# Reordered first stage, deeper attention loops and a moved gate extraction in a two-block transformer kernel

**Profiler page.** One profiled execution on the slowest core, in us unless ns is written; L12 is line 12 of the kernel. 1 busy time (PEld: TensorE's weight loads), 2 busy tenths in 40 slices (PEclk: granted clock), 3 DMA queues, 4 the chain that ended last, 5 costly groups with the idle time before them and its releaser, 6 DMA issues.

```text
span 1270.2 us, 18260 instructions
## 1 busy us (share of the span) xinstructions
PE 1169.2 (92%) x7080; PEld 1007.9 (79%) x7080; DVE 843.0 (66%) x882; ACT 585.1 (46%) x838; POOL 242.9 (19%) x167
## 2 busy tenths in 40 slices
PE   4899999799999998989989999998988889999997
PEld 1587657679999786889879999886766777999986
DVE  3574866578896968796775665858958758444434
ACT  5432454356665446433464442336534526544433
POOL 1004500103665402010002222200202000222300
PEclk8999999799999998999999997998999988999999
DMA  9675820037876886956447885974957303565550
GB/s 354 258 267 189 331 100 9 1 101 232 283 277 233 316 313 214 329 187 247 160 140 259 297 276 212 352 260 147 318 191 272 117 1 100 171 194 179 185 198 35
DMA packets 124384, 263.69 MB, mean 208 GB/s; under 512 B 8314, under 2 KB 76482, under 8 KB 114082
## 3 DMA queue, kind: packets, MB, share of 16 engines
q1 hardware_dynamic: 121265, 252.46, 56.9%
q0 software_dynamic: 2768, 8.28, 2.4%
q10 hardware_dynamic: 288, 2.10, 0.5%
HBM read 261.76 MB, written 1.05 MB: 207 GB/s over the span
## 4 chain that ended last, share of the span: by engine, by line
PE 70%; DVE 16%; issue 6%; ACT 5%; DMA 2%; POOL 0%; DVEq 0%; SPq 0%; ACTq 0%; POOLq 0%
PE ps L1616 19%; PE ps L1618 19%; PE ps L1617 19%; DVE wl L553 3%; DVE acc L565 2%; ACT wh L1165 2%; DVE x L702 1%; PE ps L1698 1%; PE ps L1870 1%; PE ps L1641 1%; PE ps L1886 1%; PE ps L1856 1%; PE ps L1742 1%; DVE xn L700 1%; DVE hraw L679 1%
## 5 line engine op out<-in xcount | busy, mean ns | idle before, releaser
L553 DVE TENSOR_TENSOR wl<-raw,wh 128x2048 fp32r<-128x2048 f32 (+1 forms) x154 | 354.6, 2303 | 279.5 <-ACT wh L1165 279.2
L1165 ACT ACTIVATE wh<-raw 128x2048 fp32r<-128x2048 f32 (+1 forms) x154 | 291.7, 1894 | 374.5 <-PE ps L1618 368.2
L1616 PE MATMUL ps<-hh,wh 128*128 128x256 f32 (+1 forms) x1192 | 342.5, 287 | 14.6 <-DVE wl L553 7.9
L1617 PE MATMUL ps<-hl,wh 128*128 128x256 f32 (+1 forms) x1192 | 340.0, 285 | 0.0
L1618 PE MATMUL ps<-hh,wl 128*128 128x256 f32 (+1 forms) x1192 | 339.8, 285 | 0.0
L1616 PEld LDWEIGHTS ps<-hh,wh 128*128 128x128 f32 (+1 forms) x1192 | 229.5, 193 | 18.5 <-DVE hl L685 5.5
L1617 PEld LDWEIGHTS ps<-hl,wh 128*128 128x128 f32 (+1 forms) x1192 | 229.7, 193 | 0.2
L1618 PEld LDWEIGHTS ps<-hh,wl 128*128 128x128 f32 (+1 forms) x1192 | 229.2, 192 | 0.2
L2300 POOL TENSOR_TENSOR gl<-hid,gh 128x256 f32 (+1 forms) x66 | 101.6, 1540 | 339.1 <-ACT gh L1470 339.1
L565 DVE SCALAR_TENSOR_TENSOR acc<-au,cs,acc 128x2048 f32<-128x2048 f32 x56 | 139.6, 2492 | 17.8 <-DMA acc<-in_ada_b_dram 13.9
L1616 PE MATMUL ps<-wh,hh 128*128 128x512 f32 (+1 forms) x352 | 139.3, 396 | 12.0 <-DVE wl L553 4.0
(11 more groups left out here) (315 smaller groups left out, 1481.8 us busy)
## 6 DMA issues: line engine op xcount, KB each, us to landing
au<-in_ada_w_dram SPq DMA_DIRECT2D x48, 1024.0 KB, 6.9
raw<-in_ffn_w_gu_dram SPq DMA_DIRECT2D x88, 512.0 KB, 4.7
raw<-in_w_up_dram SPq DMA_DIRECT2D x44, 512.0 KB, 4.8
raw<-in_ffn_w_down_dram SPq DMA_DIRECT2D x44, 512.0 KB, 4.3
au<-in_w_ada_dram SPq DMA_DIRECT2D x16, 1024.0 KB, 6.4
raw<-in_a_w_in_dram SPq DMA_DIRECT2D x32, 512.0 KB, 5.0
raw<-in_w_down_dram SPq DMA_DIRECT2D x22, 512.0 KB, 5.3
raw<-in_w_in_dram SPq DMA_DIRECT2D x16, 512.0 KB, 4.6
```

The source lines that it names most:

```text
L553: nc.vector.tensor_tensor(wl[:, s % 2, 0:n], raw[:, u % RAW, 0:n], wh[:, s % 2, 0:n].bitcast(F32), ALU.subtract).then_inc(lo_done, 1)
L1165: nc.scalar.activation(wh[:, s % 2, 0:n], raw[:, u % RAW, 0:n], ACT.Copy).then_inc(hi_done, 1)
L1616: nc.tensor.matmul(to, lh, rh, start=start, stop=False, skip_group_check=True)
L1617: nc.tensor.matmul(to, lh, rl, start=False, stop=False, skip_group_check=True)
```

**Timings so far.**

| what | before |
|---|---|
| time, median of 3 runs (range) | 1273.74 us (1271.39 to 1276.08) |
| profiled execution: own time; span | 1271.98 us; 1270.2 us |
| TensorE busy | 1169.2 us, 92% |
| VectorE busy | 843.0 us, 66% |
| ScalarE busy | 585.1 us, 46% |
| GpSimd busy | 242.9 us, 19% |
| mean granted TensorE clock | 0.962 |
| DMA in the first of 40 slices of the span (31.75 us) | 354 GB/s |
| chain that ended last | TensorE 70%, VectorE 16%, issue 6%, ScalarE 5%, DMA 2% |

**Computes.**

```python
mod = jax.nn.silu(c) @ w_ada[l] + b_ada[l]              # mod_c: the same with c_ctx
sh1, sc1, gt1, sh2, sc2, gt2 = jnp.split(mod[:, None, :], 6, axis=-1)
h = modulate(rmsnorm(x, g_norm1[l]), sh1, sc1)          # h * (1 + scale) + shift
hc = modulate(rmsnorm(ctx, g_norm1[l]), shc1, scc1)
...
x_new = x + gt1 * o
x_new = x_new + gt2 * conv_ffn(modulate(rmsnorm(x_new, g_norm2[l]), sh2, sc2), ...)

# FoX, for each block of 128 queries
logits = jnp.einsum('bhqd,bhkd->bhqk', qi, k).astype(jnp.float32) * scale
logits = logits + di[..., :, None] - dcum[..., None, :]
logits = jnp.where(kpos[None, :] <= qpos[:, None], logits, -jnp.inf)
p = jax.nn.softmax(logits, axis=-1)
return jnp.einsum('bhqk,bhkd->bhqd', p.astype(v.dtype), v)
```

**Patch.** It has four parts. First stage: the loads stand in a new order on one queue, without waits between them; the chunks are summed in the order 0, 1, 3, 2, 4, 5, 6, 7; chunk 7 is split too, in halves; the four quarters of the sum are copied by ScalarE, each as soon as it is complete. Attention: scores are two steps ahead, in four banks for MLA and up to six for FoX; transposed probabilities are copied by VectorE in even steps and by ScalarE in odd ones; the two fp32 mask products of FoX become one fp32r product, and half of the FoX output is normalised inside the loop. Boundaries (three of them): the gate products stand between the turns of row 0 and row 1, and VectorE copies the gate last. The square root of row 1 gets its first Identity earlier, in all boundaries.

```diff
-SPLIT = (1, 2, 4, 5)
+CHUNK_ORDER = (0, 1, 3, 2, 4, 5, 6, 7)
+SPLIT = (1, 2, 4, 5, 7)
+SPLIT_SLOT = (0, 1, 0, 1, 1)
...
+        SCORE_BANKS = (4, 5, 2, 3)
+        FOX_BANKS = (4, 5, 1, 3, 4, 5, 1, 3, 4, 5, 4, 5, 0, 2, 4, 5)
...
-            dve.wait_ge(mod1_used, 8)
-            for q in range(2):
-                nc.vector.tensor_copy(m1[0:4, q * HALF:(q + 1) * HALF], ps[0:4, q, :]).then_inc(m1_ready, 1)
...
                 normalise(r, 0, whole)
-                if group is not None:
-                    extract_gate(group)
                 normalise(r, 1, halves)
                 evac_low(n, hl, hh, (0, 1))
                 take(then)
                 evac_low(n, hl, hh, (2, 3))
+                if group is not None:
+                    extract_gate(group)
...
+            fox_max(0)
+            fox_max(1)
+            for h in range(FH):
+                if h + 2 < FH:
+                    fox_max(h + 2)
+                if h % 2 == 0:
+                    dve.wait_ge(fp_turned, h + 1)
...
+                    nc.vector.tensor_copy(prob_ft[:, 0, :], ps[:, 6, 0:384]).then_inc(fpt_ready, 1)
+                if h == 8:
+                    fox_half(0)
+            fox_half(1)
...
-            act.wait_ge(mod1_used, 8)
-            for q in range(2, 4):
+            for q in range(4):
+                act.wait_ge(m1_sum, q + 1)
                 nc.scalar.activation(m1[0:4, q * HALF:(q + 1) * HALF], ps[0:4, q, :], ACT.Copy).then_inc(m1_act, 1)
...
+                if t == 1 and i == 0:
+                    c = R_AT[r]
+                    act.wait_ge(sq_done, SQ_BASE[r] + 2)
+                    nc.scalar.activation(rt[:, c + 2:c + 3], ss[:, c + 1:c + 2], ACT.Identity, scale=1.0 / D,
+                                         bias=eps[:, :]).then_inc(beta_ready, 1)
...
+                if h % 2 == 0 and h >= 2:
+                    fox_copy(h - 1)
+            fox_copy(FH - 1)
...
-            def extract_then_turn(g, n):
-
-                extract(g)
+            def extract_and_turn(g, n, x_base):
+
+                extract_columns(g)
+                turn(n, xn, (0,))
+                pe.wait_ge(x_ready, x_base + 3)
+                extract_gate(g)
+                turn(n, xn, (1,))
                 pe.wait_ge(ex_taken, EX_BASE[g] + 1)
-                turn(n, xn)
-                pe.wait_ge(ex_taken, EX_BASE[g + 1])
...
-                nc.tensor.matmul(ps[:, bank, 0:P], ident, neg, start=False, stop=True, skip_group_check=True)
                 nc.tensor.matmul(ps[:, bank, P:3 * P], qt_f[:, h, P:2 * P], kt_f[:, h, :], start=False, stop=False,
                                  skip_group_check=True)
-                nc.tensor.matmul(ps[:, bank, 2 * P:3 * P], ident, neg, start=False, stop=True,
+                own = ps[:, bank, :].rearrange("p (a c) -> p a c", a=2)[:, :, 0:P]
+                nc.tensor.matmul(own, ident_r[:, :], bcast(neg_r[:, :], 1, 2), start=False, stop=True,
                                  skip_group_check=True).then_inc(fs_done, 1)
...
-            for k in range(2):
-                act.dma_start(mod1_w[k], ada[0][0][k * P:(k + 1) * P, :]).then_inc(au_loaded[k], 16)
...
+            send_rows(0, 0, FIRST_ROWS)
+            sp.dma_start(con[:, 0:P], a["shape_consts"][:, 0:P]).then_inc(in_ident, 16)
+            for k in range(3):
+                send_chunk(k)
+            send_rows(0, FIRST_ROWS, len(VEC_TILES[0]))
+            for t in (1, 2):
+                send_rows(t, 0, len(VEC_TILES[t]))
+            send_chunk(3)
             sp.dma_start(cx[:, :, :], a["ctx"][0].rearrange("(t p) d -> p t d", p=P)).then_inc(in_ctx, 16)
-            sp.wait_ge(chunk_sem(0), 16)
-            send_chunk(2)
-            sp.wait_ge(chunk_sem(1), 16)
-            send_chunk(3)
-            sp.wait_ge(in_ctx, 16)
+            send_chunk(4)
+            send_chunk(5)
             sp.dma_start(x[:, :, :], a["x"][0].rearrange("(t p) d -> p t d", p=P)).then_inc(in_x, 16)
...
             send_chunk(6)
-            sp.wait_ge(chunk_sem(4), 16)
             send_chunk(7)
...
+            for u in range(RAW):
+                send(u)
```

More of the change, by code:

```diff
@@ L39 @@
 HALF = 512
-CONST_PARTS = [("ident", 128), ("ones", 128), ("tri", 128), ("neg", 128), ("pick", 512), ("cos_r", 128),
+CONST_PARTS = [("ident", 128), ("ones", 128), ("tri", 128), ("neg", 128), ("cos_r", 128),
                ("sin_r", 128), ("cos_m", 32), ("sin_m", 32), ("diff", 512)]
@@ L148 @@
 EXTRACT_AFTER = {7: 1, 103: 7}
-EX_BANKS = {1: (6, 7, 0), 2: (6, 4, 5), 3: (0, 0, 0), 4: (4, 2, 3), 5: (6, 4, 5), 6: (0, 0, 0), 7: (7, 7, 7),
-            8: (5, 6, 7), 9: (6, 4, 5)}
+EX_BANKS = {1: (6, 7, 0), 2: (4, 2, 3), 3: (0, 0, 0), 4: (4, 2, 3), 5: (4, 2, 3), 6: (0, 0, 0), 7: (7, 7, 7),
+            8: (5, 6, 7), 9: (4, 2, 3)}
 TURN_BANKS = [(4, 5, 6, 7), (1, 2, 3, 0), (4, 5, 6, 7), (0, 1, 6, 7), (0, 1, 6, 7), (0, 1, 6, 7), (4, 5, 6, 7),
@@ L225, in build @@
         vrow = junk[:, 0:3 * P].rearrange("p (t c) -> p t c", t=3)
+        ident_r = sb("ident_r", [P, P], F32R)
+        neg_r = sb("neg_r", [P, P], F32R)
         KB = 1024
@@ L331, in columns, with fox_bank @@
             return col[:, at:at + n]
+        SCORE_BANKS = (4, 5, 2, 3)
+        FOX_BANKS = (4, 5, 1, 3, 4, 5, 1, 3, 4, 5, 4, 5, 0, 2, 4, 5)
+        def fox_bank(h):
+            return FOX_BANKS[h]
         def bcast(ap, at, n):
@@ L373, in build @@
         mod1_ready = sem("mod1_ready")
-        m1_ready = sem("m1_ready")
         m1_act = sem("m1_act")
+        m1_sum = sem("m1_sum")
         m1_turned = sem("m1_turned")
@@ L416, in build @@
         pt_ready = sem("pt_ready")
+        pt_act = sem("pt_act")
         pv_done = sem("pv_done")
@@ L465, in build @@
         fpt_ready = sem("fpt_ready")
+        fpt_act = sem("fpt_act")
+        neg_ready = sem("neg_ready")
+        fo_first = sem("fo_first")
         fpv_done = sem("fpv_done")
@@ L721, in _, with mod1_low @@
                                     cs4[:, :, 0:2].bitcast(F32), ALU.subtract).then_inc(cs_low, 1)
[L723 to L727, removed]
+            def mod1_low(i, cc=slice(0, UNIT), done=0):
+                dve.wait_ge(m_hi, i + 1 + done)
+                nc.vector.tensor_tensor(wl[:, SPLIT_SLOT[i], cc], mod1_w[SPLIT[i]][:, cc],
+                                        wh[:, SPLIT_SLOT[i], cc].bitcast(F32), ALU.subtract).then_inc(m_lo, 1)
             mod1_low(0)
+            mod1_low(1)
             dve.wait_ge(cols_turned, 3)
@@ L740, in _ @@
                     .then_inc(xnc_ready, 1)
-            mod1_low(1)
+            mod1_low(2)
+            mod1_low(3)
             for t in range(NT):
                 normalise(R_X, t, whole)
-            mod1_low(2)
-            mod1_low(3)
-            dve.wait_ge(mod1_used, 8)
-            for q in range(2):
-                nc.vector.tensor_copy(m1[0:4, q * HALF:(q + 1) * HALF], ps[0:4, q, :]).then_inc(m1_ready, 1)
+            mod1_low(4, slice(0, D))
+            mod1_low(4, slice(D, UNIT), 1)
+            take(0)
             dve.wait_ge(m1_turned, 1)
@@ L760, in _ @@
             dve.wait_ge(mod1_ready, 1)
-            take(0)
             evac_low(N_CTX, cl, ch, (0, 1))
@@ L824, in head_max @@
                 dve.wait_ge(score, it + 1)
-                nc.vector.tensor_reduce(nmax[:, it:it + 1], ps[:, 4 + it % 2, :], AX.X, ALU.max,
+                nc.vector.tensor_reduce(nmax[:, it:it + 1], ps[:, SCORE_BANKS[it % 4], :], AX.X, ALU.max,
                                         negate=True).then_inc(max_ready, 1)
             head_max(0)
+            head_max(1)
             for it in range(2 * MLA_H):
[L830 to L835, removed]
+                if it + 2 < 2 * MLA_H:
+                    head_max(it + 2)
+                if it % 2 == 0:
+                    dve.wait_ge(p_turned, it + 1)
+                    if it >= 2:
+                        dve.wait_ge(pv_done, it - 1)
+                    nc.vector.tensor_copy(prob_t[:, 0, :], ps[:, 6, :]).then_inc(pt_ready, 1)
             dve.wait_ge(p_ready, 2 * MLA_H)
@@ L1116, in fox_max, with fox_half @@
                 dve.wait_ge(fs_done, h + 1)
-                nc.vector.tensor_reduce(nmax[:, 2 * h:2 * h + 1], ps[:, 4 + h % 2, 0:P], AX.X, ALU.max, negate=True)
-                nc.vector.tensor_reduce(nmax[:, 2 * h + 1:2 * h + 2], ps[:, 4 + h % 2, P:3 * P], AX.X, ALU.max,
+                bank = fox_bank(h)
+                nc.vector.tensor_reduce(nmax[:, 2 * h:2 * h + 1], ps[:, bank, 0:P], AX.X, ALU.max, negate=True)
+                nc.vector.tensor_reduce(nmax[:, 2 * h + 1:2 * h + 2], ps[:, bank, P:3 * P], AX.X, ALU.max,
                                         negate=True).then_inc(fm_ready, 1)
[L1121 to L1134, removed]
+            def fox_half(half):
+                dve.wait_ge(fp_ready, 16 * (half + 1))
+                link(nc.vector.reciprocal(prec[:, 16 * half:16 * half + 16], psumr[:, 16 * half:16 * half + 16]))
+                dve.wait_ge(fpv_done, 8 * (half + 1))
```

(180 more changed lines are left out.)

12 lines of the change are left out of this document (removed).

**Effect.** Run time went down by 0.63%.

The changed kernel takes 1263.64 us (median of 12 runs, 1260.84 to 1272.21), the kernel before 1271.45 us in the same session (12 runs, 1267.0 to 1276.08). The ratio is 0.9937 with a 95% interval of 0.9919 to 0.9955: 8 us, or 0.6%, faster. The forecast was 14.5 us.

A forecast was written before the change was run, and what follows sets the result against it. TensorE was taken to bound the kernel, busy 92% of the span. The terms 8 + 1.5 + 6 + 1 - 2 gave 14.5 us off 1273.7, so about 1260 us, likely between 1253 and 1268.

The forecast's parts named there:

- First stage: Start of kernel: reordered loads, split chunk 7 and quarter copies make data the limit; modulation begins 8 us earlier.
- Attention: Both attention loops: MLA's end loses exposed exp and reduction, 1.5 us; FoX gains 6 us from mask product and normalising.
- Boundaries: Three boundaries: vector gate copies leave the path, gate products between turns take about 1.8 us; 2 us lost in all.
- Earlier Identity: At the boundaries: the earlier Identity may give 1 us back.
- Way to slower: Unpaced loads keep ident late, starve TensorE; its clock stays low, boundaries lose over 2 us: 1281 us; slower chance 0.03.

**Why the prediction was right, and which term of it failed.**

The main cause: the new first stage and the new attention loops gain some 15 us, and the new boundaries give half of it back. Alone on the kernel before, the first stage brings 9.8 us and the loops 5.7, and the boundaries cost 7.6. Each is known to 3 or 4 us only, and their sum, 7.9 us, fits the 8.0 that were measured. With the old boundaries put back into the changed kernel it is 10.4 us faster than with the new ones.

- **First stage, predicted 8 us: right.** The forecast took it as bound by loads, with the last chunk near 32 us and 8 us of work behind it. The trace has the last chunk at 34.7 us, ScalarE's first modulation at 41.7 instead of 48.6 and the first product of x at 51.8 instead of 60.1, and the stage alone takes 9.8 us off the time. The identity matrix for the turns (ident) came at 4.7 instead of 10.8 us; TensorE then waited for the first chunk, so its products began only 1.6 us sooner. In the kernel before, two chunks of 1 MB issued from ScalarE's queue were in flight beside it. The Trainium skill, "DMA: Bandwidth & Descriptors", section "Issuing engines are not separate DMA queues", says that transfers started by different engines run on the same 16 DMA engines and interleave. The trace before agrees: a load of 64 KB took 8.95 us beside them, and 2.8 us in the changed kernel, where it goes ahead of the chunks.
- **Attention, predicted 1.5 us for MLA and 6 for FoX: right in mechanism and, by the traces, in size.** MLA lost its exposed exp, and is 1.4 us shorter from the first transpose to the last value product. A FoX head went from 2.10 to 1.77 us because a 0.13 us product replaced two of 0.22; with its shorter end, FoX is 7.0 us shorter up to the next modulation. The time of the kernel with these loops alone shows 5.7 (2.4 to 9.0), less than the 7.5 of the forecast, which lie inside the interval.
- **Boundaries, predicted 2 us lost: this term failed.** The step was that the gate products between the turns take about 1.8 us, as at full clock, and so cost 0.6 us per boundary. At full clock that is right: with the idle time filled by extra products, the three boundaries cost 1.3 to 2.0 us more than before. But the old place of the gate products had another effect, which the forecast did not count: they ran at full clock right behind the columns, while VectorE formed the residual, and left TensorE idle for 0.7, 2.6 and 2.2 us ahead of the turn of row 0. Moved behind that turn, they leave it idle for 2.4, 3.9 and 3.9 us and run after this idle time. The granted clock (1.00 is 2.4 GHz) then is 0.53 to 0.57, the gate products take 3.3 to 3.6 us instead of 1.96, and from the turn of row 0 to the first modulation the boundaries lose 9.2 us in the trace. In the kernel before the clock fell to 0.50 and 0.64 at the second and third boundaries too, but only short turns of that stretch ran at it. Adding two or three useless products in that idle time brought the clock to 1.00 and the time from 1263.64 to 1256.44 us; with the old boundaries it is 1252.76 us. The Trainium skill, "TensorE: Matmul & The Clock Gate", section "What's actually happening", puts it so: "the default state is throttled, and activity releases the throttle." The trace agrees, with 3.45 us for the gate products after the idle time and 1.88 with it filled.
- **Earlier Identity, predicted 1 us: not separated.** It was in none of the kernels that had one part alone, and the sum of the three parts is too uncertain to show 1 us. At the three changed boundaries the traces have it off the path: in the new order row 1's turn stands behind the gate products, and with the old one row 1 waits for VectorE's copy of the gate.
- **Way to slower: half of it happened.** The forecast named a late ident, a starved TensorE and boundaries that lose more than 2 us as what could make the kernel slower. Ident was early; the boundaries did lose more, but in one part of the program.

The forecast of 1260 us (1253 to 1268; its terms sum to 1259.2) held the 1263.64 us because the range was wide enough for the term that failed: of the 6.5 us between the 14.5 forecast and the 8.0 measured, the boundaries make 5.6 by their cost alone. That it held is in part luck, as an effect that the forecast left out took back half of the gain.

**What to carry to other kernels.**

Work that fills a wait is not free to move even if it costs nothing where it stands: on TensorE it may be what keeps the clock up for the work behind the wait, or it may itself run at half clock in its new place. Price every product that is moved behind an idle time at the slow clock, and look at the granted clock of that very stretch, not at the mean of the run (0.962 and 0.959 here, while the three stretches fell to 0.53 to 0.57). A first stage that loads several MB is worth costing by bytes over measured bandwidth, with the smallest load that everything waits for issued ahead of the large ones: here it landed 6.1 us sooner, though the first products that need it began only 1.6 us sooner, and no run measured this step alone.

**What the runs showed of the hardware.**

Work that is thrown away made the kernel 7.2 us faster by the medians (1263.64 to 1256.44 us).

How the clock follows an idle time of TensorE is not fixed by its length in these traces. In the new order the idle time ahead of row 0's turn was 2.4 to 3.9 us, behind 1.8 us of products of one column, and at all six boundaries of two traces (the changed kernel, and the kernel before with the new boundaries alone) the granted clock behind it was 0.53 to 0.64. In the old order the same 2.56 us of idle time at the second boundary were followed by a clock of 0.50 in the kernel before, and of 1.00 in the trace with the new attention loops alone. The first products of x come after 2.47 us of idle time both in the changed kernel and in the one with the old boundaries put back, whose code is the same up to there: the first ran them at 0.89 in 16.2 us, the second at 1.00 in 14.7 us. Idle times of 0.61, 1.18 and 1.19 us, in the kernel with extra products, were followed by 1.00.

One fp32r product of 256 columns that reads a broadcast operand and writes two separate pieces of a bank took a slot of 0.13 us, where an fp32 product of 128 columns took 0.22.
